# The two-layer loop of a streaming encoder kernel, written out layer by layer on four engines

## The chip, the cores and the metric

The kernel runs on one core of one Trainium2 chip. The metric is the device time of one execution in microseconds (us), as the median of several runs. Three runs of the kernel before gave 2179.32, 2179.97 and 2180.55 us. Five engines work in parallel: TensorE (PE in the rows, with PEld for the loading of its weights), VectorE (DVE), ScalarE (ACT), GpSimd (POOL) and SyncE (SP). Each has its own instruction stream, and they meet only through semaphores.

## The reference

Two layers are applied one after the other to x, 256 rows of 2048 floats. Each layer adds three sub-layers to x, each between two RMS norms:

```
for i in range(2):
    h = rmsnorm(x, g[0]); y = hybrid_mixer(h, ...)        # one input projection of 2048 columns in, 16 heads, output projection
    x = x + rmsnorm(y, g[1])
    h = rmsnorm(x, g[2]); x = x + rmsnorm(memory_xattn(h, rmsnorm(mem, ...)), g[3])
    h = rmsnorm(x, g[4]); x = x + rmsnorm(conv_ffn(h, ...), g[5])   # 2048 -> 8192, conv of width 3, gelu gate, 4096 -> 2048
```

The mixer has three groups of heads: differential attention with a relative-position bias, forgetting attention with a cumulative log-forget bias, and latent attention with a rotary key. The bias table and the angles depend only on the positions. They are made once, ahead of the first layer.

## The kernel before

All weights come from memory as one stream of pieces, each 128 partitions by 1024 floats (512 KB). There are 344 pieces for a layer, and two layers and the look-ahead make 692. SP loads piece p into `raw[p % 8]`. ACT copies it in rounded form into `w_hi[p % 4]` (L953), and DVE writes the remainder into `w_lo[p % 4]` (L1259). This pair of steps is called the split of the piece. PE then multiplies with both. In the pieces whose stationary operand is the activation (L650 to L652) a piece is 12 matmuls of 512 columns. In the pieces whose stationary operand is the weight (L663 and L665, or L712 and L714 in the up-projection) it is 8 matmuls of 512 columns and 8 of 256. The split runs four pieces ahead of PE.

The activations are transposed by PE (L614), rounded by ACT (L962) and given their remainder by DVE (L1299). `h1`, `h2` and `h3` are the eight such tiles of each sub-layer. Tiles `h1` 0 to 3 of a layer are made at the end of the layer before it. Tiles 4 to 7 are made between its first pieces.

The order within a layer is a list of steps, `STEPS`, which PE, ACT and DVE all walk in the same order: a piece, a split, an evacuation of PSUM, a softmax of one head and so on. Then comes the up-projection. On PE it is a loop of 7 turns (L919) of 16 pieces, on ACT (L1220) and DVE (L1656) likewise, and on POOL (L1732) it is 8 turns. The down-projection is a loop of 2 turns on PE (L931). At a layer's end stand `END_STEPS`: the last norm on DVE (L1406 to L1356, a chain of short operations that each wait for the one before), the updates of x (L1413) and tiles `h1` 0 to 3 of the next layer.

Around all this stands one loop over the two layers on each of PE (L626), ACT (L975), DVE (L1358) and POOL (L1729). Its variable `l` is a register of the engine. Every wait inside has a target such as `l * NPIECES + p + 1`, so the engine computes a register value ahead of it. The same holds for the addresses of six transfers that ACT issues for each layer (`cols`, `rows`, `lam_row`, L1035 to L1037, and three gains). SP has a loop of its own over rounds of eight pieces.

In the first 260 us POOL builds the bias table (L1718, L1721 and L1724, 29 turns of three operations), while the other engines are already in the first layer. DVE's operations of the setup, such as the angles (L1321 to L1329), stand ahead of its loop. ACT takes their sine at L973, the last instruction ahead of its loop.

Of the kernel before, what the change touches and what calls it, by code (L numbers as in the profile page):

```python
# [34 lines left out]
D, SEQ, DEPTH = 2048, 256, 2  # L35
# [289 lines left out]
def build(nc, stream, x_in, mem_in, pos_in, posq_in, first_row_in, cols_in, h1_gains_in, rows_in, lam_in, gains_in, out):  # L325
    with ExitStack() as ctx:
# [280 lines left out]
        def _(pe):  # L607
# [15 lines left out]
                pe.wait_ge(bank_free[i % 4], i // 4 + 1)  # L623
                x_transposes(ps[:, 4 + i % 4, :], i)

            with pe.Fori(0, DEPTH) as l:  # L626
                def take_bank(item):

                    w = ITEM[item]
                    pe.wait_ge(bank_free[w % 4], l * (NITEMS // 4) + (H1_BEFORE // 4 + w // 4 + 1))  # L630
                    return bank(item)
# [316 lines left out]
        def _(act):  # L948
# [23 lines left out]
            act.wait_ge(setup_dve, 2)  # L972
            act.activation(trig[:], trig[:], ACT.Sin).then_inc(setup_act, 1)  # L973

            with act.Fori(0, DEPTH) as l:  # L975
                def split(p):

                    w = piece_width(p % NPIECES)
                    split_hi(p % SPL, p % RAW, (l * (NPIECES // RAW) + p // RAW + 1) * 16, l * NPIECES + p + 1, w)
# [273 lines left out]
        def _(dve):  # L1253
# [101 lines left out]
                        st.done(dve.tensor_tensor(t, t, nvar[:, a:b], ALU.mult))  # L1355
                    st.done(dve.scalar_tensor_tensor(out, t, 1.5, out, ALU.add, ALU.mult))  # L1356

            with dve.Fori(0, DEPTH) as l:  # L1358
                st.base, st.n = l * DVE_STEPS + SET, 0

                def split(p):
# [326 lines left out]
        @block.gpsimd  # L1688
        def _(pool):

            pool.memset(ident[:], 0.0)
            pool.memset(mask_b[:], 0.0)
            pool.memset(mask_c[:], 0.0).then_inc(pool_step, 1)
            pool.wait_ge(pool_step, 1)
            pool.affine_select(out=ident[:], in_=ident[:], compare_op=ALU.not_equal, fill=1.0, base=0,
                               pattern=[[-1, P]], channel_multiplier=1).then_inc(setup_pool, 1)

            pool.affine_select(out=mask_b[:, 0:P], in_=mask_b[:, 0:P], compare_op=ALU.is_ge, fill=NEG, base=0,
                               pattern=[[-1, P]], channel_multiplier=1).then_inc(pool_step, 1)
            pool.affine_select(out=mask_b[:, P:384], in_=mask_b[:, P:384], compare_op=ALU.is_ge, fill=NEG, base=P,  # L1700
                               pattern=[[-1, SEQ]], channel_multiplier=1).then_inc(pool_step, 1)

            pool.memset(mask_c[0:CHUNK, CHUNK:P], NEG).then_inc(pool_step, 1)
            pool.memset(mask_c[0:CHUNK, 384 - CHUNK:384], NEG).then_inc(pool_step, 1)
            pool.wait_ge(pool_step, 5)
            pool.sem_inc(setup_pool, 1)

            pool.wait_ge(tab_ready, 1)
            def over_heads(row):
                return row.unsqueeze(1).to_broadcast([P, H_A, 384])  # L1710

            def over_columns(col):
                return col.unsqueeze(2).to_broadcast([P, H_A, 384])

            n = 5
            for j in range(1, 30):

                pool.tensor_scalar(ind[:], rel[:], float(EDGES[j]), None, ALU.is_ge).then_inc(pool_step, 1)  # L1718
                n += 1
                pool.wait_ge(pool_step, n)  # L1720
                pool.tensor_tensor(btmp[:], over_heads(ind[:]), over_columns(dtab[:, j, :]), ALU.mult).then_inc(pool_step, 1)  # L1721
                n += 1
                pool.wait_ge(pool_step, n)
                pool.tensor_tensor(bias[:], bias[:], btmp[:], ALU.add).then_inc(pool_step, 1)  # L1724
                n += 1
            pool.wait_ge(pool_step, n)
            pool.sem_inc(bias_done, 1)

            with pool.Fori(0, DEPTH) as l:  # L1729
                pool.wait_ge(par_here, l * 48 + 48)  # L1730
                pool.sem_inc(gate, 1)
                with pool.Fori(0, UPG // 2) as i:  # L1732
                    for half in range(2):
                        g = i * 2 + half

                        pool.wait_ge(up_mul_ready, l * UPG + g + 1)
                        pool.tensor_copy(cw[:], cols[:, bass.ds(g * 16 + CCONV, 16)]).then_inc(cw_ready, 1)
                        pool.wait_ge(cw_ready, l * UPG + g + 1)

                        pool.wait_ge(up_free[half], l * (UPG // 2) + i + 2)  # L1740
                        pool.sem_inc(gate, 1)
                        for nt in range(4):
                            ins = pool.tensor_scalar(up_c[:, nt, :], up_u[:, nt, :], cw[:, 4 * nt + 2:4 * nt + 3],  # L1743
                                                     cw[:, 4 * nt + 3:4 * nt + 4], ALU.mult, ALU.add)
                        ins.then_inc(up_aff_ready, 1)
# [103 lines left out]
```

## Time and profile before

| what | us |
|---|---|
| median of three runs | 2179.97 |
| lowest and highest run | 2179.32 and 2180.55 |
| profiled execution: span, first to last instruction | 2178.6 |
| PE busy in the span | 2040.2 (94%) |
| DVE busy | 1520.8 (70%) |
| ACT busy | 1084.3 (50%) |
| POOL busy | 406.3 (19%) |

The span is that of one profiled execution. The median of the runs is 1.4 us above it, which is what lies around the first and the last instruction, and the scatter of the runs. Busy shares are averages over stages with different limits, so the rows below are taken stage by stage.

### The profile page before, as it was taken

Reading aid. Unit: us, or ns where it says so; the run is one execution under the profiler, and the core shown is the slowest. Engines: PE = TensorE matmul, PEld = TensorE weight load, DVE = VectorE, ACT = ScalarE, POOL = GpSimd, SP = SyncE. Lnnn points to the kernel's source line nnn. Section 1 sums busy time; section 2 is a strip of 40 time slices with the busy share of each in tenths; the row PEclk is TensorE's granted clock in tenths of the full one; section 3 lists DMA queues with packets and bytes.
Section 4 is the critical chain, followed back from the end, with each engine's and each line's share of the span. In section 5 each row is a group of like instructions: output and inputs, shape, how many; then the busy total and the mean of one; then the engine's idle time right before and its main releaser. Section 6 shows DMA issues by size and latency. Waiting matters only on the chain.

```text
span 2178.6 us, 33139 instructions
## 1 busy us (share of the span) xinstructions
PE 2040.2 (94%) x10740; PEld 1735.5 (80%) x10740; DVE 1520.8 (70%) x2150; ACT 1084.3 (50%) x1687; POOL 406.3 (19%) x259
## 2 busy tenths in 40 slices
PE   3666899999899999999998999999989999999997
PEld 3645788788688888888877888878878888888886
DVE  7999766768677777775446656677767777777445
ACT  3333454565555555544445655455645555554443
POOL 7999800000002212220000000000001212221000
PEclk8877999999999999999999999999999999999999
DMA  4433444655445555556554744465544555556653
GB/s 167 152 108 124 134 143 141 221 184 184 145 154 184 182 191 175 193 188 214 194 193 166 250 149 142 136 232 181 171 142 168 187 194 181 196 182 207 208 193 116
DMA packets 104781, 379.76 MB, mean 174 GB/s; under 512 B 12000, under 2 KB 12768, under 8 KB 103392
## 3 DMA queue, kind: packets, MB, share of 16 engines
q1 hardware_dynamic: 102112, 367.18, 50.0%
q10 hardware_dynamic: 2560, 11.20, 1.4%
q8 instruction: 60, 0.98, 0.2%
q14 instruction: 49, 0.40, 0.1%
HBM read 376.23 MB, written 2.10 MB: 174 GB/s over the span
## 4 chain that ended last, share of the span: by engine, by line
PE 84%; DVE 9%; issue 4%; ACT 1%; DMA 0%; DVEq 0%; ACTq 0%; SPq 0%
PE ps L712 22%; PE ps L650 11%; PE ps L652 11%; PE ps L651 11%; PE ps L714 11%; PE ps L663 8%; PE ps L665 4%; DVE w_lo L1259 3%; PE ps L614 1%; PE ps L871 1%; DVE x L1413 1%; ACT w_hi L953 1%; DVE h_t L1299 1%; PE ps L870 0%; PE ps L885 0%
## 5 line engine op out<-in xcount | busy, mean ns | idle before, releaser
L1259 DVE TENSOR_TENSOR w_lo<-raw,w_hi 128x1024 fp32r<-128x1024 f32 (+2 forms) x692 | 905.2, 1314 | 503.2 <-ACT w_hi L953 495.9
L953 ACT ACTIVATE w_hi<-raw 128x1024 fp32r<-128x1024 f32 (+2 forms) x692 | 710.5, 1032 | 544.7 <-PE ps L652 287.2
L712 PE MATMUL ps<-h_t,w_hi 128*128 128x512 f32 x2048 | 723.5, 399 | 4.5 <-DVE h_t L1299 2.3
L714 PE MATMUL ps<-h_t,w_lo 128*128 128x256 f32 x2048 | 573.5, 280 | 0.0
L712 PEld LDWEIGHTS ps<-h_t,w_hi 128*128 128x128 f32 x2048 | 386.7, 189 | 98.5 <-issue 4.4
L714 PEld LDWEIGHTS ps<-h_t,w_lo 128*128 128x128 f32 x2048 | 387.9, 189 | 0.0
L1743 POOL TENSOR_SCALAR up_c<-up_u,cw 128x256 f32<-128x256 f32 x128 | 127.3, 1006 | 1182.3 <-DVE up_u L1635 1182.3
L663 PE MATMUL ps<-h_t,w_hi 128*128 128x512 f32 x768 | 278.6, 405 | 1.6 <-DVE w_lo L1259 1.6
L665 PE MATMUL ps<-h_t,w_lo 128*128 128x256 f32 x768 | 215.5, 281 | 0.0
L650 PE MATMUL ps<-w_hi,act_t 128*128 128x512 f32 x512 | 199.2, 389 | 0.0
L652 PE MATMUL ps<-w_hi,act_t 128*128 128x512 f32 x512 | 199.2, 389 | 0.0
L651 PE MATMUL ps<-w_lo,act_t 128*128 128x512 f32 x512 | 199.2, 389 | 0.0
L650 PE MATMUL ps<-w_hi,h_t 128*128 128x512 f32 (+2 forms) x320 | 124.2, 388 | 70.5 <-DVE w_lo L1259 70.4
L663 PEld LDWEIGHTS ps<-h_t,w_hi 128*128 128x128 f32 x768 | 144.9, 189 | 39.8 <-issue 4.0
L665 PEld LDWEIGHTS ps<-h_t,w_lo 128*128 128x128 f32 x768 | 145.7, 190 | 0.3
L650 PEld LDWEIGHTS ps<-w_hi,h_t 128*128 128x128 f32 x320 | 65.2, 204 | 83.3 <-DVE w_lo L1259 47.8
L651 PE MATMUL ps<-w_lo,h_t 128*128 128x512 f32 (+2 forms) x320 | 119.2, 373 | 0.0
L652 PE MATMUL ps<-w_hi,h_t 128*128 128x512 f32 (+2 forms) x320 | 119.0, 372 | 0.0
L1724 POOL TENSOR_TENSOR bias<-bias,btmp 128x1536 f32<-128x1536 f32 x29 | 112.0, 3861 | 2.3
L650 PEld LDWEIGHTS ps<-w_hi,act_t 128*128 128x128 f32 x512 | 96.1, 188 | 20.0
L651 PEld LDWEIGHTS ps<-w_lo,act_t 128*128 128x128 f32 x512 | 96.1, 188 | 20.0
L652 PEld LDWEIGHTS ps<-w_hi,act_t 128*128 128x128 f32 x512 | 96.1, 188 | 19.8
(270 smaller groups left out, 2650.6 us busy)
## 6 DMA issues: line engine op xcount, KB each, us to landing
raw<-stream SPq DMA_DIRECT2D x692, 512.0 KB, 4.0
gain_a<-gains_in ACTq DMA_DIRECT2D x4, 1024.0 KB, 6.3
m_nat<-mem_in ACTq DMA_DIRECT2D x2, 2048.0 KB, 10.4
x<-x_in SPq DMA_DIRECT2D x4, 512.0 KB, 9.2
gain_f<-gains_in ACTq DMA_DIRECT2D x2, 1024.0 KB, 7.9
out<-x SPq DMA_DIRECT2D x4, 512.0 KB, 2.8
cols<-cols_in ACTq DMA_DIRECT2D x2, 163.0 KB, 2.3
lam_row<-lam_in ACTq DMA_DIRECT2D x2, 128.0 KB, 3.4
```

The costliest lines, as they stand in the source:

```text
L614: mm = pe.transpose(b[:, kk * SEQ + tb * P:kk * SEQ + (tb + 1) * P], x[:, tb, (2 * i + kk) * P:(2 * i + kk + 1) * P], ident[:])
L650: pe.matmul(dst, s_hi, hi[:, j, :], start=f, stop=False, skip_group_check=True)
L651: pe.matmul(dst, s_hi, lo[:, j, :], start=False, stop=False, skip_group_check=True)
L652: mm = pe.matmul(dst, s_lo, hi[:, j, :], start=False, stop=e, skip_group_check=True)
L663: pe.matmul(dst, hi[:, j, nt * P:(nt + 1) * P], src[:, c, :, :], start=f, stop=False, skip_group_check=True)
L665: mm = pe.matmul(dst[:, SEQ:2 * SEQ], lo[:, j, nt * P:(nt + 1) * P], src[:, c, 0, :], start=False, stop=e, skip_group_check=True)
L712: pe.matmul(dst, hi[:, cc, nt * P:(nt + 1) * P], h_t[:, c, :, :], start=(c == 0), stop=False, skip_group_check=True)
L714: mm = pe.matmul(dst[:, SEQ:2 * SEQ], lo[:, cc, nt * P:(nt + 1) * P], h_t[:, c, 0, :], start=False, stop=(c == KC - 1), skip_group_check=True)
L953: act.activation(w_hi[:, slot, 0:width], raw[:, rslot, 0:width], ACT.Copy).then_inc(hi_ready, 1)
L1259: dve.tensor_tensor(w_lo[:, slot, 0:width], raw[:, rslot, 0:width], w_hi[:, slot, 0:width].bitcast(F32), ALU.subtract).then_inc(lo_ready, 1)
L1724: pool.tensor_tensor(bias[:], bias[:], btmp[:], ALU.add).then_inc(pool_step, 1)
L1743: ins = pool.tensor_scalar(up_c[:, nt, :], up_u[:, nt, :], cw[:, 4 * nt + 2:4 * nt + 3], cw[:, 4 * nt + 3:4 * nt + 4], ALU.mult, ALU.add)
```

## The change

The four loops over the layers become loops of Python. `l` is then a number when the program is built: each engine's code for a layer stands there twice, targets of waits are constants, and addresses of transfers are fixed. The inner loops of the up- and the down-projection remain, twice each, and values that depend on their own variable `i` are still computed in registers. SP's stream does not change.

```diff
@@ -623,7 +623,7 @@   (PE)
-            with pe.Fori(0, DEPTH) as l:
+            for l in range(DEPTH):
                 def take_bank(item):
@@ -972,7 +972,7 @@   (ACT)
-            with act.Fori(0, DEPTH) as l:
+            for l in range(DEPTH):
                 def split(p):
@@ -1355,7 +1355,7 @@   (DVE)
-            with dve.Fori(0, DEPTH) as l:
+            for l in range(DEPTH):
                 st.base, st.n = l * DVE_STEPS + SET, 0
@@ -1726,7 +1726,7 @@   (POOL)
-            with pool.Fori(0, DEPTH) as l:
+            for l in range(DEPTH):
                 pool.wait_ge(par_here, l * 48 + 48)
```

Two places in the streams, with the semaphores that each row waits for. ISA and REGISTER_ALU are register operations. First ACT, from the sine ahead of the loop to the first split of the first layer, before:

```order
L973 ACT_TABLE_LOAD
L973 ACTIVATE trig<-trig 128x64 [waits setup_dve]
L975 UNCONDITIONAL_BRANCH
L975 ISA
L1035 ISA [waits x_ready]
L1035 DMA cols<-cols_in 128x326
L1036 ISA
L1036 DMA rows<-rows_in 128x14
L1037 ISA
L1037 DMA lam_row<-lam_in 128x256
L988 ISA
L962 ACT_TABLE_LOAD
```

And in the changed program, at the same place of the same engine:

```order
L973 ACT_TABLE_LOAD
L973 ACTIVATE trig<-trig 128x64 [waits setup_dve]
L1035 DMA cols<-cols_in 128x326 [waits x_ready]
L1036 DMA rows<-rows_in 128x14
L1037 DMA lam_row<-lam_in 128x256
L962 ACTIVATE h_t<-ps,h_gains 128x256 [waits bank_done]
L962 ACTIVATE h_t<-ps,h_gains 128x256
L953 ACTIVATE w_hi<-raw 128x1024 [waits split_free,landed4]
```

The table load at L962, which stood at the head of each turn of the loop, is gone. In the changed program one stands at L1129 instead, once in each layer, ahead of the exponential for `lam` after piece 8.

Then PE, at the end of a layer. Before, its last rows are these, and the branch leads back to the top of the loop:

```order
L769 REGISTER_ALU
L614 MATMUL ps<-ident,x 128x128 [waits bank_free3,x_ready]
L614 MATMUL ps<-ident,x 128x128 x3
L626 REGISTER_ALU
L626 COMPARE_AND_BRANCH
```

In the changed program the code of the second layer follows directly:

```order
L614 MATMUL ps<-ident,x 128x128 [waits bank_free3,x_ready]
L614 MATMUL ps<-ident,x 128x128 x3
L650 MATMUL ps<-w_hi,h_t 128x512 [waits bank_free0,lo_ready,acc_free0]
L651 MATMUL ps<-w_lo,h_t 128x512
L652 MATMUL ps<-w_hi,h_t 128x512
```

The register operation, the branch, and the register operations at the top of the loop (L626, L638, L697) no longer stand between the last transposes and the first piece.

## Rows read from the trace of the kernel before

**Rows 1.** Busy time in stretches: layer 1's front, its attention, both up-projections.
```profile
core 0: us, PE busy (x) PEld busy (x) DVE busy (x) ACT busy (x) POOL busy (x), PEclk, DMA share, GB/s
46.00:212.00 166.00, 102.89 (x459) 87.35 (x460) 154.79 (x121) 57.97 (x113) 161.41 (x59) 0.78 0.36 122
265.70:589.00 323.30, 320.31 (x1701) 268.71 (x1702) 224.39 (x403) 179.47 (x356) 1.47 (x2) 0.99 0.51 172
628.10:975.00 346.90, 346.89 (x1954) 300.50 (x1955) 251.28 (x305) 179.76 (x183) 75.54 (x75) 1.00 0.57 187
1655.50:1996.00 340.50, 340.50 (x1954) 297.31 (x1955) 251.57 (x306) 179.50 (x183) 74.18 (x75) 1.00 0.57 191
```

**Rows 2.** One line, L638, on PE's sequencer: count, min/median/max ns.
```profile
L638 PEldq FUSED_REGOPS  x354: 47/85/118, 12.1 to 2155.7; - x177
```

**Rows 3.** Waits of PE from 265.7 us on: us, times, longest.
```profile
PE ps L614 <- DVE x L1413: 21.7, 4, 5.4
```

**Rows 4.** PE's timeline where layer 2 begins.
```profile
1150.34 0.42 PE L614 MATMUL ps<-ident,x 128*128 128x128 f32 x1
1153.34 0.49 PE L650 MATMUL ps<-w_hi,h_t 128*128 128x512 f32 x1 [2.59 <-DVE w_lo L1259]
...
1157.78 0.60 PE L614 MATMUL ps<-ident,x 128*128 128x128 f32 x4
1158.13 0.48 PE L650 MATMUL ps<-w_hi,h_t 128*128 128x512 f32 x1
```

**Rows 5.** PE's own branch of the layer loop: min/median/max ns.
```profile
L626 PEldq COMPARE_BRANCH  x2: 67/1742/3417, 1149.6 to 2170.6; - x2
```

**Rows 6.** DVE's timeline at the same place.
```profile
1150.90 0.87 DVE L1299 SCALAR_TENSOR_TENSOR h_t<-ps,h_gains,h_t 128x256 fp32r<-128x256 f32 x2
1151.69 1.22 DVE L1259 TENSOR_TENSOR w_lo<-raw,w_hi 128x1024 fp32r<-128x1024 f32 x1
1152.82 1.67 DVE L1413 SCALAR_TENSOR_TENSOR x<-y_f,rst,x 128x256 f32<-128x256 f32 x4
1154.41 2.44 DVE L1299 SCALAR_TENSOR_TENSOR h_t<-ps,h_gains,h_t 128x256 fp32r<-128x256 f32 x6
```

**Rows 7.** Busy time and granted clock (the third number from the end) around it.
```profile
1147.00:1151.00 4.00, 3.67 (x16) 3.18 (x16) 4.00 (x12) 2.77 (x7) 0.00 (x0) 0.55 0.01 4
1151.00:1153.30 2.30, 0.00 (x0) 0.00 (x0) 2.30 (x5) 1.20 (x4) 0.00 (x0) 1.00 0.01 4
1153.30:1157.30 4.00, 3.96 (x11) 3.09 (x12) 3.54 (x10) 0.91 (x1) 0.00 (x0) 0.59 0.63 193
```

**Rows 8.** ACT's timeline where layer 1 begins.
```profile
44.17 0.26 ACT L973 ACTIVATE trig<-trig 128x64 f32<-128x64 f32 x1 [23.48 <-DVEq L1330]
...
45.47 0.34 ACTq L1037 DMA_DIRECT2D lam_row<-lam_in  x1
45.90 1.28 ACT L962 ACT_TABLE_LOAD   x1 [1.48 <-issue]
47.20 0.84 ACT L962 ACTIVATE h_t<-ps,h_gains 128x256 fp32r<-128x256 f32 x2
47.93 1.05 ACT L953 ACTIVATE w_hi<-raw 128x1024 fp32r<-128x1024 f32 x1
```

**Rows 9.** DVE and POOL in the same stretch.
```profile
44.12 3.41 POOL L1724 TENSOR_TENSOR bias<-bias,btmp 128x1536 f32<-128x1536 f32 x1
47.62 1.17 POOL L1718 TENSOR_SCALAR ind<-rel 128x384 f32<-128x384 f32 x1
...
49.01 3.68 DVE L1259 TENSOR_TENSOR w_lo<-raw,w_hi 128x1024 fp32r<-128x1024 f32 x1
```

**Rows 10.** DVE's timeline in the last norm of layer 1.
```profile
1142.49 0.69 DVE L1395 TENSOR_TENSOR y_f<-ps,gain_f 128x512 f32<-128x512 f32 x1
1143.41 0.16 DVE L1406 TENSOR_REDUCE ysum<-ysq 128x2 f32<-128x8 f32 x1 [0.23 <-DVE y_f L1395]
```

**Rows 11.** PE's branch of the up-projection loop.
```profile
L919 PEldq COMPARE_BRANCH  x14: 76/208/243, 670.4 to 1963.2; - x14
```

## The prediction

> **What bounds the kernel now.** I read the windows first, because the page's shares (PE 94%, DVE 70%) average over unlike stages. They split the run in two [rows 1]. From 46 to 212 us PE is busy for 102.9 of 166 us, while DVE is busy for 154.8 and POOL for 161.4: the bias table and the splits hold each other up, and PE waits for them. From 265.7 us on PE is the bound: 320.3 of 323.3 us in the attention of layer 1, 346.9 of 346.9 in its up-projection, 340.5 of 340.5 in that of layer 2. So the next question is whether any of PE's time there is register work, and which waits of PE are left.
>
> Register work first. PE runs some hundreds of register operations, for instance 354 at L638, of 47 to 118 ns [rows 2]. They sit on its sequencer, which works while the queue of matmuls drains, and PE shows no idle time in the stretches where most of them stand [rows 1]. What they cost on PE in steady state is therefore nothing. The cover is the queue; if it were gone the cost would be 354 by 85 ns, 30 us, and there would be gaps in the windows, which there are not.
>
> Then the waits of PE from 265.7 us on. The largest is for the update of x, 21.7 us in 4 waits, at the ends of the norms [rows 3]. The timeline shows one more place: where layer 2 begins, between 1150.34 and 1153.34 us [rows 4].
>
> **The change part by part.**
>
> *The turn of the layer, PE.* The branch of the layer loop takes 3.417 us on PE when it is taken [rows 5], and it starts at 1149.6, when the last transposes are already queued, so it lasts to 1153.0. The first matmul of layer 2 follows at 1153.34 [rows 4]. What it needs is tile `h1` 0, which DVE finishes at 1150.90 + 0.87 = 1151.77 [rows 6]. The row names the split at 1151.69 as the releaser, but that split is piece 3 of layer 2. Piece 0 was split three pieces earlier. Without the branch PE starts at about 1151.8, 1.5 us sooner.
>
> The clock adds to this. PE was granted 0.55 while it did the transposes, 1.00 while it stood idle, and 0.59 again in the stretch that followed, from 1153.3 to 1157.3 [rows 7]. Piece 0 took from 1153.34 to 1157.78, 4.4 us [rows 4]. In steady state a piece of as many columns (6144) takes 2.77 us: 340.5 us for some 123 pieces of the up-projection [rows 1]. With the idle time cut from 2.6 to about 1.1 us I expect full clock, and piece 0 ends at about 1154.6. Then the next limit appears: the transposes of `h1` 4 need the last update of x, done at 1154.49, and piece 1 needs `h1` 1, the first of three tiles in the group that begins at 1154.41, done at 1155.3 [rows 6]. Piece 1 then starts at about 1155.3 against 1158.13 before [rows 4]. This is 2.8 us sooner, and from there PE is the bound. The bounds of this term are 0 (something else is late) and 3.0 (all the idle time between the two matmuls). With the slow clock kept it is 1.5. I take 2.8.
>
> *The same turn on ACT, DVE and POOL.* ACT loses a table load and three pairs of register operations there. They are hidden: ACT's next work there is tile `h1` 4, whose transposes PE starts only at 1157.78 [rows 4]; without the table load ACT is free well before the 1154.6 at which they come now. DVE's queue holds updates and tiles up to 1156.85 [rows 6], so its branch costs nothing. POOL has nothing to do until the up-projection.
>
> The Trainium skill (Runtime: NRT & Kernel Launch, Instruction fetch mechanics) says that code is fetched ahead in sequence, that a taken branch to code no longer held forces a fetch first, and that this is why kernels prefer full unrolling. The branch of 3.4 us agrees [rows 5]. By that rule alone one would book 3.4 us; the rows leave 1.5 of it exposed.
>
> *The start of layer 1, ACT.* After the sine at 44.17 ACT issues three transfers up to 45.81, loads a table for 1.28 us, and starts tile `h1` 4 at 47.20 [rows 8]. The change removes the load and the register pairs between the transfers. The tile then starts near 45.5, 1.7 us sooner, and the copy of piece 4, 47.93 to 48.98 before, ends near 47.3. The load that now stands at L1129 can run while ACT waits for DVE's product there, so I count it at nothing; with no such wait it would cost its 1.28 us once in a layer.
>
> What this is worth is decided by DVE and POOL. The first `w_lo` of the loop took 3.68 us instead of 1.22, from 49.01 to 52.69 [rows 6, 9]. The POOL operation that started at 44.12 ended at 47.53 [rows 9]. A split that is ready at 47.4 can go in at that boundary and end near 48.7, 4.0 us sooner; POOL's next operation then starts 1.1 us later. If it just misses the boundary, nothing is gained. Upper bound: one turn of 4.0 us. From below: another order of turns may lose as much, -4.0. The stretch is saturated on both sides [rows 1], so a turn gained early is partly paid back later. I take half, 2.0.
>
> The Trainium skill (SBUF — State Buffer, on the shared port pair) says that DVE and GpSimd share ports under an exclusive lock, held for a whole instruction. The stretched `w_lo` agrees. By that rule the sum of both engines' port work is fixed while POOL is busy, and an earlier start would be worth about 0 instead of 2.
>
> *Register operations on DVE.* In the norms each short operation waits for the one before, with a target in a register. The targets are computed while that operation runs, so they add little. Exposed is only what stands between two waits, such as the 0.23 us ahead of L1406 [rows 10]; about 0.1 us of it goes. There are four such places on PE's path [rows 3]: 0.4 us. Upper bound 0.9 (all of it), lower bound 0.
>
> *The inner loops.* They remain, with the same bodies. Their branches take 208 ns at the median [rows 11] and are hidden. No change.
>
> **The sum.** 2.8 + 2.0 + 0.4 = 5.2 us. Against the execution's own span: 2178.6 - 5.2 = 2173.4. The median of the runs stood 1.4 above that span, so 2174.8 us.
>
> **The rivals.**
>
> *Both up-projections run at the quicker pace.* The two up-projections are the same code with the same counts, 1954 matmul records in each window, yet 346.9 us in layer 1 and 340.5 in layer 2, both at full clock with no idle time [rows 1]. So there are two paces of the same stream, 1.9% apart, and which one holds seems to be settled as the stretch begins and kept to its end. The change shifts what comes before both. If layer 1 falls into the quicker pace too, 6.4 us more are gained: 2168.4. For it: the pace is not bound to the code. Against it: three runs agree within 1.2 us, so it repeats for a given program, and nothing says which way it falls.
>
> *Both run at the slower pace.* The same with the other sign: 2174.8 + 6.4 = 2181.2, no change within what can be told.
>
> *The early gain is not had.* The front of layer 1 keeps its order of turns or loses one, and only the turn of the layer counts: 2174.8 + 2 to + 6, 2177 to 2181.
>
> *The inner loops lose their code (slower).* Today the branch back at L919 costs 208 ns, so the body is still held when it is taken. The bodies now lie elsewhere in streams twice as long. If a body no longer fits into what the engine holds, each branch back costs what the layer branch cost: there are 14 taken ones (six for each up loop and one for each down loop), at 1.5 us exposed 21 us, so 2196, and at the full 3.4 us 48 us. It decides from the point where the median at L919 rises from 0.2 us to above about 1 us, which the queue no longer covers. Against it: the body has the same length as before.
>
> *The change does not do what it says.* Waits in the inner loops still use registers, so part of the waits is unchanged. Since register work costs nothing there, the time is the same as in the forecast.
>
> **How the numbers follow.** The forecast 0.40. Both quick 0.15. Both slow 0.15. Early gain not had or a turn lost 0.24. Inner loops 0.06. What a measurement can tell from no change is 0.2%, 4.4 us, so the line for faster is 2175.6, only 0.8 above the forecast. Of the forecast's 0.40 I count 0.26 below the line, of both quick all 0.15, of the early-gain case 0.02: faster 0.43. Slower than 2184.3: the inner loops 0.06, and 0.07 for both slow together with lost turns: 0.13. The rest, 0.44, is within. The range goes from 2167 (both quick and the whole turn early) to 2183 (both slow and a turn lost).
>
> **What would show it.** Right: the first piece of layer 2 starts within 0.2 us of the end of `h1` 0, and piece 1 about 5 us after the last transposes; the first `w_lo` after the sine ends near 48.7; no table load between the sine and `h1` 4. Wrong: the windows of the up-projections differ from 346.9 and 340.5 by several us; the branch at L919 is long; PE is ahead at 212 us by more than 4 us or behind.

## The result, and the profile after

| | median, us | lowest to highest | runs |
|---|---|---|---|
| before, in the same session | 2173.79 | 2171.26 to 2180.97 | 20 |
| after | 2168.6 | 2158.87 to 2174.78 | 20 |

The ratio is 0.9964, with a 95% interval of 0.9953 to 0.9975: the change makes the kernel 0.36% faster. (The ratio is not the quotient of the two medians, which is 0.9976.) The forecast was 2174.8 us, with "within 0.2%" at 0.44 and "faster" at 0.43. The time is 6.2 us lower, though inside the range of 2167 to 2183, and the change is more than 0.2%.

Two things did not agree from the start. The profiled spans differ by 11.4 us (2178.6 before, 2167.2 after), the medians by 5.2. And the runs of both kernels do not scatter around one value. They stand in groups. Of before, 12 runs lie between 2171.3 and 2174.3 and 8 between 2176.3 and 2181.0. Of after, 4 lie between 2158.9 and 2161.9, 10 between 2166.2 and 2169.1, and 6 between 2172.4 and 2174.8.

The page of the changed kernel, span and busy times:

```profile
span 2167.2 us, 31085 instructions
## 1 busy us (share of the span) xinstructions
PE 2038.6 (94%) x10740; PEld 1737.0 (80%) x10740; DVE 1517.7 (70%) x2150; ACT 1084.8 (50%) x1687; POOL 407.6 (19%) x259
```

PE's busy time fell by 1.6 us only (2040.2 before), so nearly all of the 11.4 us is idle time of PE. Here are its windows, first the front of layer 1, then the up-projections of layers 1 and 2. The columns are those of [rows 1].

```profile
46.00:212.00 166.00, 112.09 (x517) 95.23 (x518) 158.33 (x126) 62.33 (x122) 161.49 (x58) 0.82 0.40 131
...
618.40:958.70 340.30, 340.30 (x1953) 299.64 (x1954) 251.31 (x304) 179.54 (x183) 74.41 (x75) 1.00 0.60 190
1637.80:1985.00 347.20, 347.20 (x1955) 300.89 (x1956) 251.58 (x305) 179.82 (x183) 75.62 (x76) 1.00 0.59 187
```

In the front PE was busy for 112.1 us of the same 166, against 102.9 in [rows 1]. And the two paces of the up-projection have changed places. Before, layer 1 took 346.9 us and layer 2 took 340.5. Now layer 1 is the quick one. In these two profiles that cancels out.

The waits of PE up to the end of the front (256.4 us now, 265.7 before) show the gain: those ahead of L650 fell from 73.7 us to 63.6, in 12 and 11 waits, one of which is now put down to issue. Before, then after; the columns are those of [rows 3].

```profile
PE ps L650 <- DVE w_lo L1259: 73.7, 12, 21.4
```
```profile
PE ps L650 <- DVE w_lo L1259: 56.4, 10, 17.3
PE ps L650 <- issue: 7.2, 1, 7.2
```

The whole account, by marks in PE's timeline. "Front" is the start of the first matmul behind PE's last long wait of the front (L885). "Turn" is from the last matmul of layer 1's down-projection to the first of piece 1 of layer 2. A piece of an up-projection is marked by its first matmul of 256 columns.

| part | before | after | gained |
|---|---|---|---|
| front ends at | 265.73 | 256.45 | 9.3 |
| rest of layer 1's attention | 323.74 | 324.77 | -1.0 |
| up-projection 1, start of its 9th piece to start of its 128th | 336.38 | 330.03 | 6.35 |
| turn of the layer | 16.87 | 15.57 | 1.3 |
| layer 2 up to its up-projection | 458.80 | 458.53 | 0.3 |
| up-projection 2, likewise | 330.03 | 336.38 | -6.35 |

Without the two up-projections these make 9.9 of the 11.4 us. Nearly all of the other 1.5 us lies in the first eight pieces of up-projection 1, which took 29.68 us before and 28.26 after. The granted clock stayed low for longer there before: 0.60 from 598.4 to 606.0 us, against 0.78 from 590.1 to 598.0 after. The 1.0 us lost in the attention is of the same kind: in its first 34.3 us the clock was 0.95 before and 0.91 after, with 190 and 183 matmuls. With one profile of each, neither can be put down to the change.

**The turn of the layer.** PE's timeline, to be held against [rows 4]:

```profile
1133.71 0.85 PE L614 MATMUL ps<-ident,x 128*128 128x128 f32 x3
1135.70 0.77 PE L650 MATMUL ps<-w_hi,h_t 128*128 128x512 f32 x1 [1.15 <-DVE h_t L1299]
...
1139.25 0.59 PE L652 MATMUL ps<-w_hi,h_t 128*128 128x512 f32 x1
1139.68 0.39 PE L650 MATMUL ps<-w_hi,h_t 128*128 128x512 f32 x1
```

The idle time is 1.15 us instead of 2.59, and the releaser is now tile `h1` 0 itself, as worked out. But piece 0 still ran slowly: 0.63 us a matmul at a granted clock of 0.50, and 0.39 only from 1139.68 on. The clock did not come back with the shorter pause in this execution, so 1.3 us are gained here and not 2.8.

**The start of layer 1.** ACT's timeline, to be held against [rows 8], and with it the first split on DVE and POOL, against [rows 9]:

```profile
43.53 0.26 ACT L973 ACTIVATE trig<-trig 128x64 f32<-128x64 f32 x1 [23.48 <-DVEq L1330]
43.53 0.33 ACTq L1035 DMA_DIRECT2D cols<-cols_in  x1
...
44.88 0.84 ACT L962 ACTIVATE h_t<-ps,h_gains 128x256 fp32r<-128x256 f32 x2 [1.10 <-issue]
45.61 1.06 ACT L953 ACTIVATE w_hi<-raw 128x1024 fp32r<-128x1024 f32 x1
```
```profile
43.48 3.43 POOL L1724 TENSOR_TENSOR bias<-bias,btmp 128x1536 f32<-128x1536 f32 x1
46.99 2.02 POOL L1718 TENSOR_SCALAR ind<-rel 128x384 f32<-128x384 f32 x1
```
```profile
46.70 1.28 DVE L1259 TENSOR_TENSOR w_lo<-raw,w_hi 128x1024 fp32r<-128x1024 f32 x1
```

Tile `h1` 4 starts 2.3 us sooner, but 0.64 us of this is no gain of the change: the sine, and POOL's operation beside it, started that much sooner in this execution (43.53 against 44.17, and 43.48 against 44.12). In the kernels that keep ACT's loop the sine started anywhere from 43.3 to 44.2 us. Counted from the sine, the tile starts 1.35 us behind it instead of 3.03, 1.7 us sooner. `w_lo` of piece 4 goes in at the end of POOL's operation at 46.91 and ends at 47.98, against 47.53 and 52.69 before: 4.1 us sooner counted from that boundary, the upper bound of that step. What came of it was more than that: 9.3 us at the end of the front, or 8.6 without the 0.64. Where the second part comes from is seen 20 us later. First DVE and POOL before, then DVE and POOL after:

```profile
67.90 2.69 DVE L1356 SCALAR_TENSOR_TENSOR rst_x<-rtmp,rst_x 128x2 f32<-128x2 f32 x1
70.62 0.46 DVE L1351 TENSOR_SCALAR rtmp<-rst_x,nvar 128x1 f32<-128x1 f32 x2
71.11 2.97 DVE L1356 SCALAR_TENSOR_TENSOR rst_x<-rtmp,rst_x 128x2 f32<-128x2 f32 x1
...
74.99 7.92 DVE L1259 TENSOR_TENSOR w_lo<-raw,w_hi 128x576 fp32r<-128x576 f32 x3 [0.23 <-DVE rst_x L1356]
```
```profile
67.82 2.75 POOL L1721 TENSOR_TENSOR btmp<-ind,dtab 128x1536 f32<-128x1536 f32 x1
70.65 3.41 POOL L1724 TENSOR_TENSOR bias<-bias,btmp 128x1536 f32<-128x1536 f32 x1
74.14 1.17 POOL L1718 TENSOR_SCALAR ind<-rel 128x384 f32<-128x384 f32 x1
75.39 2.96 POOL L1721 TENSOR_TENSOR btmp<-ind,dtab 128x1536 f32<-128x1536 f32 x1
```
```profile
66.67 0.16 DVE L1356 SCALAR_TENSOR_TENSOR rst_x<-rtmp,rst_x 128x2 f32<-128x2 f32 x1
66.98 8.07 DVE L1259 TENSOR_TENSOR w_lo<-raw,w_hi 128x576 fp32r<-128x576 f32 x3
```
```profile
66.78 2.75 POOL L1721 TENSOR_TENSOR btmp<-ind,dtab 128x1536 f32<-128x1536 f32 x1
69.60 3.85 POOL L1724 TENSOR_TENSOR bias<-bias,btmp 128x1536 f32<-128x1536 f32 x1
73.54 1.57 POOL L1718 TENSOR_SCALAR ind<-rel 128x384 f32<-128x384 f32 x1
```

Before, two operations of DVE on 128x2 elements, 0.16 us elsewhere, took 2.69 and 2.97 us: each ends where an operation of POOL ends. The three splits behind them begin at 74.99, a little ahead of the POOL operation at 75.39. After, the same three splits begin at 66.98, at the POOL operation of 66.78. Before, POOL's eighth operation of this kind (L1721) is the one at 75.39; after, the one at 66.78 is its seventh. So DVE's place in POOL's cycle of three operations is nearly the same, but one whole cycle earlier. A cycle took 7.6 to 10.1 us, 8.71 on average in both kernels. The lead of the same split in time varies on the way, from 4.9 to 14.8 us, and is 9.2 to 9.4 from the 45th split to the 58th. At the end of the front it is one cycle again. POOL's last operations of the 29th cycle before, then those of the 28th after:

```profile
259.30 2.82 POOL L1721 TENSOR_TENSOR btmp<-ind,dtab 128x1536 f32<-128x1536 f32 x1
262.20 4.29 POOL L1724 TENSOR_TENSOR bias<-bias,btmp 128x1536 f32<-128x1536 f32 x1
```
```profile
250.03 2.82 POOL L1721 TENSOR_TENSOR btmp<-ind,dtab 128x1536 f32<-128x1536 f32 x1
252.93 4.29 POOL L1724 TENSOR_TENSOR bias<-bias,btmp 128x1536 f32<-128x1536 f32 x1
```

The front ends 6.4 us behind the first of the two in either kernel (265.73 and 256.45). POOL itself gains nothing: its last operation of the table ends at 265.95 instead of 266.49, and its first L1721 had begun 0.65 us sooner (14.78 against 15.43).

### The profile page after: what moved, and what is told of

It is laid out like the page before. It is cut to its first block, busy times and chain, and to the rows that moved or that the text cites. A ratio compares the mean times of both kernels' runs of the same rounds, so it can differ in the third digit from the quotient of the medians.

```text
span 2167.2 us, 31085 instructions
## 1 busy us (share of the span) xinstructions
PE 2038.6 (94%) x10740; PEld 1737.0 (80%) x10740; DVE 1517.7 (70%) x2150; ACT 1084.8 (50%) x1687; POOL 407.6 (19%) x259
## 4 chain that ended last, share of the span: by engine, by line
PE 87%; DVE 10%; issue 2%; ACT 1%; DMA 0%; ACTq 0%; DVEq 0%; SPq 0%
PE ps L712 22%; PE ps L650 11%; PE ps L652 11%; PE ps L651 11%; PE ps L714 11%; PE ps L663 10%; PE ps L665 5%; DVE w_lo L1259 4%; PE ps L614 1%; DVE h_t L1299 1%; DVE x L1413 1%; PE ps L871 1%; PE ps L885 1%; PE ps L870 0%; DVE rtmp L1351 0%
## 5 line engine op out<-in xcount | busy, mean ns | idle before, releaser
L1259 DVE TENSOR_TENSOR w_lo<-raw,w_hi 128x1024 fp32r<-128x1024 f32 (+2 forms) x692 | 893.7, 1297 | 502.0 <-ACT w_hi L953 496.9
L650 PE MATMUL ps<-w_hi,act_t 128*128 128x512 f32 x512 | 199.2, 389 | 0.0
L650 PE MATMUL ps<-w_hi,h_t 128*128 128x512 f32 (+2 forms) x320 | 123.4, 385 | 60.7 <-DVE w_lo L1259 59.4
L650 PEld LDWEIGHTS ps<-w_hi,h_t 128*128 128x128 f32 x320 | 65.3, 204 | 73.7 <-DVE w_lo L1259 56.6
L650 PEld LDWEIGHTS ps<-w_hi,act_t 128*128 128x128 f32 x512 | 96.1, 188 | 19.9
```

Source lines behind the costliest of these rows:

```text
L650: pe.matmul(dst, s_hi, hi[:, j, :], start=f, stop=False, skip_group_check=True)
L1259: dve.tensor_tensor(w_lo[:, slot, 0:width], raw[:, rslot, 0:width], w_hi[:, slot, 0:width].bitcast(F32), ALU.subtract).then_inc(lo_ready, 1)
```

## The experiments

Where an edit names "before", the rest of the kernel is that of before; where it names "after", that of after. Front, turn and pace are the marks of the table above, each from the one profile of the run. The pace is told as the times of the up-projections of layer 1 and layer 2.

**ACT's loop alone.** Before, with one line:

```diff
-            with act.Fori(0, DEPTH) as l:
+            for l in range(DEPTH):
```

> Only ACT's loop over the layers is written out; PE, DVE and POOL keep theirs. Theory (turns): the gain of the front comes from ACT's earlier start of tile h1 4 (no table load, no register pairs), which lets the first split of the loop in at an earlier end of a POOL operation. Then this kernel has it too: the first w_lo after the sine ends near 48 instead of 52.7 us, and the last wait of the front (PE L885 on ACT s_sb) ends near 256.5 instead of 265.7. The turn of the layer stays as before (3.0 us between the last transposes and the first matmul). Rival (register operations on DVE): the front stays as before, 265.7. Time: by the theory about 9 to 10 us below the kernel before at equal pace of the up-projections; by the rival the same as before.

The median was 2172.7 us, ratio 0.9947 (0.9926 to 0.9968). The front ended at 257.18, against 265.73 and 256.45. `h1` 4 started at 45.22. Its turn, 16.87, is that of before. So the whole gain of the front comes from ACT's stream, and none of that of the turn.

**The table load put back behind the sine.** After, with a scratch exponential:

```diff
             act.activation(trig[:], trig[:], ACT.Sin).then_inc(setup_act, 1)
+            act.activation(scr_e[:], h1_gains_all[:, 0:1], ACT.Exp)
```

> All four loops written out, and one exponential on ACT right behind the sine, which brings a table load of 1.28 us back to that place in layer 1 (and takes the one at L1129 away). Theory (turns): tile h1 4 starts near 46.4 instead of 44.9, the first split misses the end of the POOL operation at 46.9, and the front ends like the kernel before, near 265, 8 us or more later than in the changed kernel; the rest as in the changed kernel. Rival (register operations on DVE): the front keeps its gain, 256 to 258.

It gave 2170.02 us, ratio 0.9937 (0.9914 to 0.9959), and a front of 257.35. The load did return, but it ran from 43.72 to 45.00 beside the issue of the three transfers (43.45 to 44.75), and `h1` 4 started at 45.12, 1.68 us behind the sine against 1.35 after. The edit did not bring back the delay, so it tells nothing against the load as a cause. The expectation of 46.4 for `h1` 4 and of a lost front was wrong. The run shows that the place of the load counts: ahead of the issues it is hidden, behind them (as in [rows 8]) it is not.

**DVE's loop alone, and PE's loop alone.** Before, with the same one-line edit in DVE's stream, or in PE's.

> Only DVE's loop is written out. Theory (turns): the start of layer 1 on ACT is as before, so the first w_lo ends near 52.7 us and the front ends near 265; at most one POOL operation (4 us) is won or lost on the way. Rival (register operations on DVE): the front ends near 256.

> Only PE's loop is written out. Theory: front as before (265.7). At the turn of the layer PE starts about 0.1 us behind the end of tile h1 0 instead of 1.6 behind, and the time from the last matmul of layer 1 to piece 1 of layer 2 is 15.6 instead of 16.9 us, so at equal pace 1.3 us below the kernel before. Rival (the 3.4 us of the branch count in full): 3.4 us below.

DVE alone gave 2173.09 us, ratio 0.9958 (0.9939 to 0.9977), with a front of 264.33 and a turn of 16.93. PE alone gave 2178.09, ratio 0.9975 (0.9958 to 0.9992), with a front of 266.06 and a turn of 14.16. In PE's the first matmul of layer 2 ran at full clock, and the turn was 2.7 us shorter, near the forecast's 2.8 and not the 1.3 expected ahead of this run. In this profile 1.6 us of it was given back in layer 2's attention (460.36 against 458.80): from 1226 to 1234 us the granted clock was 0.79, with PE busy throughout. So PE's loop holds the gain of the turn and nothing of the front. With DVE's loop alone the front ends 1.4 us sooner than before, but the sine stood 0.8 us sooner in that execution (43.36), and the front ended in the same cycle of POOL as before, so this is not a gain of DVE's loop.

**ACT delayed again, with all loops written out.** After, with one scratch exponential behind the three transfers in layer 1, or with three scratch operations that load three tables:

```diff
                 act.dma_start(lam_row[:], lam_in[l].partition_broadcast(P)).then_inc(par_here, 16)
+                if l == 0:
+                    act.activation(scr_e[:, 0:1], h1_gains_all[:, 0:1], ACT.Exp)
+                    act.activation(scr_e[:, 1:2], h1_gains_all[:, 0:1], ACT.Sin)   # the second kernel only
+                    act.activation(scr_e[:, 2:3], h1_gains_all[:, 0:1], ACT.Exp)   # the second kernel only
```

> The changed kernel with one small exponential on ACT behind the three transfers of layer 1, so that a table load stands where the kernel before has it (the load at L1129 goes). The run with the load ahead of the transfers had hidden it behind them. Theory (turns): tile h1 4 starts near 46.4 instead of 44.9, its split is ready near 48.2, behind the end of the POOL operation at 46.9 but ahead of the next long one; the front ends between 256 and 265, at whichever turn it then falls into, and the difference to 256.5 is a whole POOL operation (3 to 4 us) or more, or nothing. Rival (fewer register operations on ACT all along the front): the front ends at 256.5 plus at most 1.5.

> The same with three table loads and three small functions, some 4.3 us, behind the transfers of layer 1. Theory (turns): tile h1 4 starts near 49.3, later than in the kernel before (47.2), the first split ends near 56 and the front near 265 or later, although all register operations are gone. Rival (fewer register operations on ACT): the front ends near 256.5 + 4.3 = 261 at the latest.

These two decide against the register operations. Every register wait of the layer loops is gone in them, yet their fronts ended at 264.85 and 264.12, as before. Their medians were 2170.92, ratio 0.9955 (0.9935 to 0.9976), and 2170.09, ratio 0.9943 (0.9919 to 0.9968); what these owe to the pace is told below. With the one load, `w_lo` of piece 4 still ended at 49.57, 3.1 us sooner than before; but DVE then met the longer POOL operations, and its three splits of 576 columns began at 73.90, just ahead of POOL's eighth L1721 (75.07), where those of before began too (74.99 and 75.39). So the first boundary alone does not decide it. ACT's timeline with the one load, in the same stretch as above:

```profile
45.14 1.28 ACT L1040 ACT_TABLE_LOAD   x1 [1.08 <-issue]
46.44 0.20 ACT L1040 ACTIVATE scr_e<-h_gains_all 128x1 f32<-128x1 f32 x1
46.55 0.82 ACT L963 ACTIVATE h_t<-ps,h_gains 128x256 fp32r<-128x256 f32 x2
```

With the front marks of every profile with the bias table the gain has the form of a step, not of a slope. "Behind the sine" is counted from the start of the sine, which takes out what differs between the executions ahead of it. The last column is the cycle of POOL in which the front ends:

| kernel | `h1` 4 starts on ACT at | behind the sine | front ends at | cycle |
|---|---|---|---|---|
| after | 44.88 | 1.35 | 256.45 | 28 |
| after, grouped (below) | 44.79 | 1.35 | 256.46 | 28 |
| after, second profile (below) | 44.93 | 1.36 | 256.46 | 28 |
| ACT alone | 45.22 | 1.36 | 257.18 | 28 |
| load behind the sine | 45.12 | 1.68 | 257.35 | 28 |
| one load | 46.55 | 2.75 | 264.85 | 29 |
| POOL alone (below) | 46.30 | 3.03 | 264.87 | 29 |
| before, grouped (below) | 46.70 | 3.03 | 265.27 | 29 |
| before | 47.20 | 3.03 | 265.73 | 29 |
| PE alone | 46.70 | 3.03 | 266.06 | 29 |
| DVE alone | 47.07 | 3.71 | 264.33 | 29 |
| three loads | 49.36 | 5.74 | 264.12 | 29 |

In all twelve the front ends 6.42 or 6.43 us behind the start of an L1721 operation of POOL. It is the 28th up to 1.68 us behind the sine and the 29th from 2.75 us on, and 3.0 us more cost nothing. So what is gained is one whole cycle of POOL or nothing.

The two kernels on either side of the step did not part at the start. With the load behind the sine and with the one load, the 10th split began at the same place of POOL's cycle, 1.17 us ahead of its eighth L1721 (72.81 and 73.98, 73.90 and 75.07). They parted at the 20th split, at 99.30 and 101.95 us. The second waited 1.46 us there for ACT, which had waited for PE. PE's granted clock was 0.58 from 86.1 to 98.1 us in it, against 0.86 in the same stretch (85.0 to 97.0) of the first. How near a start may come and still gain the cycle is therefore not told by ACT's start alone.

**Without the bias table.** Before and after, each with the 29 turns of three POOL operations that build the table left out, and nothing else.

```diff
-            for j in range(1, 30):
+            for j in range(1, 1):
```

> The kernel before without POOL's 29 turns on the bias table (that part of the output is left out), so that DVE has no turns to wait for. It is the reference for the next one. Front ends far earlier than 265.7, near 150 to 180 us.

> The changed kernel without POOL's 29 turns on the bias table. Theory (turns): without POOL the front gains only what ACT starts earlier plus the few exposed register operations, 1.5 to 2.5 us against the kernel before without the table, not 9. Rival (register operations): it gains the 9 us here too. At the turn of the layer and in the pace of the up-projections nothing new: each of the two up-projections takes 330.0 or 336.4 us for its 120 pieces.

One run each: 2077.18 and 2074.18 us. ACT's `h1` 4 started 1.4 us sooner in the changed one (26.53 against 27.95), `w_lo` of piece 4 ended 1.4 us sooner, and at piece 32 PE was 0.8 us ahead. At piece 40 it was 4.0 us ahead. The windows show why (columns of [rows 1]); first of before without the table, then of after without it:

```profile
94.00:104.00 10.00, 10.00 (x57) 9.09 (x56) 4.76 (x9) 6.10 (x12) 0.00 (x0) 0.83 0.75 258
104.00:114.00 10.00, 10.00 (x38) 8.07 (x38) 6.08 (x16) 5.84 (x20) 0.00 (x0) 0.83 0.62 209
```
```profile
94.00:104.00 10.00, 10.00 (x64) 8.97 (x63) 5.11 (x11) 6.45 (x14) 0.00 (x0) 1.00 0.80 281
104.00:114.00 10.00, 10.00 (x46) 8.29 (x45) 7.58 (x14) 6.64 (x19) 0.00 (x0) 1.00 0.75 247
```

PE was busy throughout in both, but the one had a granted clock of 0.83 in either window. The 3.2 us are a dip of the clock, for which I have one profile of each and no cause. By the mark of the front the two are 4.0 us apart (161.67 and 157.70), against the 1.5 to 2.5 expected. Without POOL the early start is thus worth 0.8 us, and with the dip 4.0, not 9. The rest of the gain of the front is made by POOL and DVE.

The spans of the two tell less than this (2075.4 and 2072.4). The second had two up-projections at the slower pace and the first one, so at equal pace they are 9.4 us apart. But these lie elsewhere than in the front: 4.4 us ahead of up-projection 1 with the dip in them, 2.5 at the turn (18.19 and 15.73), and 3.3 in layer 2's attention, where the kernel with the loops kept had a second dip (0.83 from 1125 to 1145 us, PE busy throughout); the first pieces of up-projection 2 give 1.0 back. Whether the two dips have to do with the loops stays open.

**The two paces.** The weight-stationary pieces issue a matmul of 512 columns and one of 256 in turn. This experiment groups them: four and four in the up-projection, two and two elsewhere. It was put into the kernel after and into the kernel before. The work is the same.

```diff
                         for nt in range(4):
                             dst = ps[:, 4 * half + nt, :]
                             pe.matmul(dst, hi[:, cc, nt * P:(nt + 1) * P], h_t[:, c, :, :], ...)
+                        for nt in range(4):
+                            dst = ps[:, 4 * half + nt, :]
                             mm = pe.matmul(dst[:, SEQ:2 * SEQ], lo[:, cc, nt * P:(nt + 1) * P], ...)
```

> The changed kernel, with one more edit: in the weight-stationary pieces PE issues the matmuls of 512 columns in a group and then those of 256 columns (4 and 4 in the up-projection, 2 and 2 elsewhere), instead of one of each in turn. The work is the same. Theory (the two paces of the up-projection, 330.03 and 336.38 us for 120 pieces, are two stable patterns of the alternation of long and short matmuls): without the alternation there is one pace, the runs of this kernel form one cluster within about 3 us, and the median is at most that of the changed kernel, about 2168, perhaps below 2160 if the one pace is the quick one or quicker. Rival A (the pace is drawn for other reasons, such as the memory stream): the two values remain 6.35 us apart and the runs still form clusters. Rival B (grouping costs, since four short ones in a row show the loading of their weights): one pace, but slower than 336.38, and the median above 2175.

> The kernel before with the same grouping of the matmuls and no unrolled loop. Theory: one pace here too, so that the difference between this kernel and the one of e9 is the direct effect of the change with the pace taken out: 11 us as the profiles showed at equal pace (front 9, turn of the layer 1.3, the rest about 1), each cluster within 3 us. Rival (the gain of the front was one draw of the order of turns between DVE and POOL, not a repeatable one): the difference is 2 to 5 us and the scatter of either is over 5 us.

| | median | lowest to highest, runs | up-projections | front | turn |
|---|---|---|---|---|---|
| grouped, loops kept | 2179.11 | 2178.12 to 2183.84, 12 | 333.99, 333.99 | 265.27 | 17.74 |
| grouped, loops written out | 2166.46 | 2164.58 to 2168.61, 6 | 333.99, 333.99 | 256.46 | 15.45 |

The windows of both up-projections, loops written out:

```profile
617.60:961.50 343.90, 343.90 (x1952) 300.19 (x1953) 250.78 (x304) 179.76 (x183) 74.96 (x75) 1.00 0.57 188
1638.80:1982.50 343.70, 343.70 (x1952) 300.03 (x1951) 250.75 (x304) 179.57 (x183) 74.85 (x75) 1.00 0.57 188
```

All four up-projections take the same time to the hundredth, between the two paces of the ungrouped kernels. The groups of runs are gone: 11 of the 12 runs with loops kept lie within 1.9 us, and the 6 with loops written out within 4.0, a little more than the 3 expected. So the two paces belong to the alternation of long and short matmuls. Against each other the two kernels give the effect of the change with the pace taken out: 2179.11 - 2166.46 = 12.65 us, 0.58%. Their spans give 2176.9 - 2165.5 = 11.4 us: front 8.8, turn 2.3, the rest 0.3. Grouping itself gained nothing: the ratios to the kernel before were 1.0011 (1.0001 to 1.0022) with loops kept and 0.9948 (0.9933 to 0.9964) with loops written out, and the latter is that of the unedited changed kernel below.

**POOL's loop alone, and the changed kernel again.** Before with the one-line edit in POOL's stream; and after, unedited, with a new profile.

> The kernel before with the layer loop written out on POOL alone. Theory: nothing, ratio 1.000 within 0.002. POOL starts its bias table at the same time, the front keeps its turns (last matmul of the front section near 264 to 266 us), and its branch at the layer's turn is hidden. Rival (POOL's own loop start shifts the turns in the front): the front ends more than 2 us earlier or later than 265.7.

> The changed kernel once more, unedited, with a new profile and runs in the same session as the grouped ones. Theory (the pace is drawn for each execution and the front's gain is not): its front ends near 256.5 us again, not near 265; the two up-projections take 330.03 or 336.38 us each in some combination; the runs lie in clusters 6.35 us apart, near 2160, 2168 and 2174. Rival (the front's 9 us were one draw): the front ends anywhere from 256 to 266.

POOL alone gave 2179.63 us, ratio 1.0013 (1.0000 to 1.0027), a front of 264.87 and a turn of 16.87: nothing, as expected. The changed kernel gave 2167.16 us, ratio 0.9949 (0.9931 to 0.9966). Its front ended at 256.46, 0.01 us from the first profile. Its up-projections took 336.38 and 330.03 us, in the order opposite to the first profile of the same program. Its turn took 14.05 us instead of 15.57. The timeline there:

```profile
1138.74 2.56 PE L614 MATMUL ps<-ident,x 128*128 128x128 f32 x11
1142.43 0.47 PE L650 MATMUL ps<-w_hi,h_t 128*128 128x512 f32 x1 [1.14 <-DVE h_t L1299]
...
1145.29 0.60 PE L614 MATMUL ps<-ident,x 128*128 128x128 f32 x4
1145.94 0.47 PE L650 MATMUL ps<-w_hi,h_t 128*128 128x512 f32 x1
```

The pause is the same 1.14 us, but here the clock came back: piece 0 took 2.86 us (1142.43 to 1145.29) instead of 4.67.

## Why the prediction came out as it did

*What bounds the kernel.* Held. Register work costs PE nothing in steady state: with PE's loop alone written out, the front is that of before (266.06), and both up-projections took 330.03 us, the quicker of the two paces that before has too.

*The turn of the layer.* The mechanism held. PE starts 0.14 us behind `h1` 0 (1135.70 against 1135.56). The size depends on the clock and varies between executions of one program: 1.3 us in the first profile, near the 1.5 that the prediction gave for a clock that stays low, and 2.8, its chosen value, in the second. (Its upper bound, 3.0 us, is the distance between two starts; the idle time in that row is 2.59.) The profiles with the bias table, ungrouped matmuls and PE's loop written out had a turn of 14.05 to 14.16 three times and of 15.5 to 15.7 three times. What decides it stays open. The cost of ACT, DVE and POOL at the turn was nothing, as said: the turn is 16.9 us with any one of them alone.

*The start of layer 1.* This is the term that failed: 2.0 us chosen, bounds -4.0 and 4.0, and 9.3 measured, 8.6 of them counted from the sine. The first step was right: 1.7 us forecast for ACT and 1.7 measured from the sine (1.28 of it the load), and `w_lo` of piece 4 forecast for 48.7 and measured at 47.98, where POOL's boundary stood 0.62 us sooner than before. Two assumptions were wrong. The upper bound was one POOL operation of 4 us, but DVE goes in step with POOL's cycle of three operations, 8.7 us on average. And "a turn gained early is partly paid back later" has it backwards: in step with POOL nothing was paid back, and half of the gain was made later, where a short operation of DVE no longer had to sit out a long one of POOL. Two of the prediction's own signs of being wrong showed: the front was ahead by more than 4 us at 212 us (PE had been busy for 9.2 us more), and the windows of the up-projections had changed. The Trainium skill (SBUF — State Buffer, on the shared port pair) says that the lock is held for a whole instruction. The DVE operations that end with POOL's agree, 2.69 us for one of 128x2 elements. By the reading drawn from it in the prediction, that the sum of both engines' port work is fixed, the gain would have been 0. The measurement decides against that reading: POOL's table ended 0.5 us sooner after beginning 0.65 sooner, and in that time more splits had been done.

That ACT's start is the cause is shown, by the edit on ACT alone and by the two delays. That the step is a cycle of POOL is shown by the twelve profiles, in which the front ends at one and the same place of POOL's 28th or 29th cycle, and by the 0.8 us without POOL. Which meeting of the two engines on the way settles it stays open. Each kernel with a part of the change has one profile, and in three of them the lowest runs don't fit theirs: 2166.35 us (DVE alone), 2164.95 (one load) and 2163.43 (three loads), where the profiled execution, without slow layers, would have taken 2171.6, 2170.6 and 2168.5. What those executions had is not shown.

*The register operations on DVE.* Forecast 0.4 us on four waits for the update of x. Nothing came of it. The waits after, from the front's end on, are 11.0 + 10.7 = 21.7 us in four, and [rows 3] had 21.7:

```profile
PE ps L614 <- DVE x L1413: 11.0, 2, 5.7
PE ps L614 <- issue: 10.7, 2, 5.4
```

*The inner loops.* Held. The branch of the up-projection loop has the median of [rows 11]:

```profile
L919 PEldq COMPARE_BRANCH  x14: 76/208/243, 659.8 to 1951.4; - x14
```

*The pace.* The rival "both up-projections run at the quicker pace" named the two paces, but weighed them wrongly. Its number, 2168.4, is close to the measured 2168.6 by luck: the median run of after stands in the group with one slow layer. "Three runs agree within 1.2 us, so it repeats for a given program" was the second failure. The pace is not bound to a kernel or a layer: both values occur in both layers, with loops kept and written out, and in two executions of the same program in opposite order. An execution can have none, one or two slow layers, 6.35 us each. That gives three groups of runs: near 2160, 2168 and 2174 for after, near 2173, 2179 and 2186 for before. The three runs ahead of the prediction were all of the middle group. The median of before was 2173.79 in the first session and 2185.27, 2179.59 and 2179.18 in the later ones. What sets the odds is open. In the first session after had 6 of 20 runs in its upper group and before none, and in the second before had 15 of 25 in its own, so neither kernel is the slower one throughout. The groups explain the 5.2 us between the medians of the first session: the median run of before had no slow layer, that of after had one. With 6.35 us added this makes 11.6, in line with the 11.4 of the spans and the 12.65 of the grouped kernels. The forecast's base stood 6 us high (the middle group instead of the lowest, as the session went), and the effect was put at less than half (5.2 of 11.4). That the medians of the first session differ by just the 5.2 us forecast is luck: it is 11.4 less one slow layer. The time is off by the 6.2 us of the base alone for the same reason.

The ratios of the single parts are to be read in this light: they compare mixtures. By spans, with 6.35 us taken off for each slow layer, before stands at 2172.3, POOL alone at 2171.3, PE alone at 2169.1, DVE alone at 2169.9, ACT alone at 2162.5 and all four at 2160.9 and, in the second profile, 2159.7. POOL's loop changed nothing that could be found, so differences of about 1 us say nothing, and of the 2.4 us of DVE alone only the 1.4 of the earlier front have a place in the marks.

## What to carry to other kernels

Writing out an outer loop is worth little for its register work, which hides behind a full queue. Look at what the compiler or the loop puts at the loop's head, such as a table load, and whether an engine that has fallen out of step with another waits behind it. Where two engines exclude each other operation by operation, as DVE and POOL do here, price an earlier start as a step of the other engine's whole cycle or nothing, with the cycle as the upper bound. Before two executions are compared, take out what differed ahead of the change, here 0.64 us at the sine. When repeated runs of one kernel stand in groups, find the two values in the profile before you trust a median of three.

## What the hardware showed unexpectedly

- The same stream of alternating matmuls of 512 and 256 columns ran at full clock in either of two patterns. The starts were 117 and 230 ns apart in turn (347 ns a pair), or in a sequence of three pairs of 113 and 233, 117 and 241, 120 and 236 ns (353 ns a pair). An up-projection keeps its pattern from start to end. With the two kinds in groups there was one pattern (351 ns a pair). How a pattern is chosen stays open.
- Two pauses of PE of 1.14 and 1.15 us at the same place of the same program were followed by the full clock once and by the half clock for 4 us once. The clock also fell without a pause: to 0.83 in windows in which PE was busy for all of 10.00 us.
- A table load of ScalarE that stands ahead of three transfers in its stream ran beside their issue and, with the small exponential behind it, cost 0.33 us. Behind them the same pair cost 1.40 us, of which the load is 1.28.
